# Splitting the shared expert over three stages of a mixture-of-experts block, and working out the overflow table during the expert blocks

**Profiler page.** One profiled execution on the slowest core, in us unless ns is written; L12 is line 12 of the kernel. 1 busy time (PEld: TensorE's weight loads), 2 busy tenths in 40 slices (PEclk: granted clock), 3 DMA queues, 4 the chain that ended last, 5 costly groups with the idle time before them and its releaser, 6 DMA issues. The chain is left out here.

```text
span 2540.0 us, 30442 instructions
## 1 busy us (share of the span) xinstructions
PE 2315.5 (91%) x10562; PEld 1740.4 (69%) x10562; DVE 1566.4 (62%) x2462; ACT 1175.5 (46%) x1854; POOL 299.0 (12%) x223
## 2 busy tenths in 40 slices
PE   5997878999999999983999899999989979999997
PEld 3874664676777767752666578888867756888885
DVE  6975544777777777758555457537555545673673
ACT  5223542666666666644444444324334433442341
POOL 0000000211121111210343000000023310000000
PEclk8996889999999999995999899999999988999998
DMA  7204404899999999956421222222232211323222
GB/s 278 86 14 167 183 4 184 292 364 354 350 357 359 356 352 357 373 211 257 169 71 41 67 92 99 91 96 95 83 139 69 70 46 38 120 91 108 89 80 80
DMA packets 86753, 427.38 MB, mean 168 GB/s; under 512 B 19728, under 2 KB 19856, under 8 KB 51056
## 3 DMA queue, kind: packets, MB, share of 16 engines
q1 hardware_dynamic: 67344, 392.32, 42.5%
q0 software_dynamic: 19296, 33.60, 3.6%
HBM read 415.36 MB, written 38.80 MB: 179 GB/s over the span
## 5 line engine op out<-in xcount | busy, mean ns | idle before, releaser
L1810 DVE TENSOR_TENSOR w_gu_low<-raw,w_gu_high 128x1024 fp32r<-128x1024 f32 x264 | 322.6, 1223 | 121.9 <-ACT w_gu_high L1759 109.2
L1759 ACT ACTIVATE w_gu_high<-raw 128x1024 fp32r<-128x1024 f32 x264 | 279.8, 1060 | 108.5 <-PE banks L1715 107.7
L2739 PE MATMUL banks<-h_high,w_high 128*128 128x512 f32 x704 | 276.1, 392 | 6.0 <-DVE w_low L2836 6.0
L2739 PE MATMUL banks<-h_low,w_high 128*128 128x512 f32 x704 | 275.8, 392 | 0.0
L2739 PE MATMUL banks<-h_high,w_low 128*128 128x512 f32 x704 | 275.7, 392 | 0.0
L1727 PE MATMUL banks<-raw,act_t 128*128 128x512 f32 x528 | 237.6, 593 | 0.9 <-ACT act_t L1782 0.9
L1715 PE MATMUL banks<-w_gu_high,x_t_high 128*128 128x512 f32 x528 | 214.1, 405 | 2.0 <-DVE x_t_low L1817 2.0
L1715 PE MATMUL banks<-w_gu_high,x_t_low 128*128 128x512 f32 x528 | 207.9, 394 | 0.0
L1715 PE MATMUL banks<-w_gu_low,x_t_high 128*128 128x512 f32 x528 | 207.6, 393 | 0.0
L2763 ACT ACTIVATE w_high<-raw 128x2048 fp32r<-128x2048 f32 (+2 forms) x74 | 124.1, 1677 | 150.0 <-PE banks L2749 146.3
L2800 DVE TENSOR_TENSOR w_low<-raw,w_high 128x2048 fp32r<-128x2048 f32 (+2 forms) x74 | 148.2, 2003 | 55.9 <-ACT w_high L2763 55.5
(11 more groups left out here) (461 smaller groups left out, 4672.1 us busy)
## 6 DMA issues: line engine op xcount, KB each, us to landing
raw<-in_w_e SPq DMA_DIRECT2D x198, 1024.0 KB, 10.8
raw<-in_w_up SPq DMA_DIRECT2D x42, 1024.0 KB
w_ada<-in_w_ada_later SPq DMA_DIRECT2D x16, 1024.0 KB
expert_rows<-y_rows SPq DMA_DIRECT2D x16, 1024.0 KB, 12.2
raw<-in_w_down SPq DMA_DIRECT2D x16, 768.0 KB
w_qkv<-in_w_even SPq DMA_DIRECT2D x7, 1536.0 KB
w_qkv<-in_w_odd SPq DMA_DIRECT2D x7, 1536.0 KB
raw<-in_w_down SPq DMA_DIRECT2D x16, 640.0 KB
```

Source lines behind the costliest of these rows:

```text
L1759: act.activation(w_gu[c].high[:].rearrange("p j n -> p (j n)"), ex.chunk(c, s), ACT.Copy).then_inc(gu_high, 1)
L1810: dve.tensor_tensor(w_gu[c].low[:].rearrange("p j n -> p (j n)"), ex.chunk(c, s), w_gu[c].high[:].rearrange("p j n -> p (j n)").bitcast(F3 ...
L2739: mm = pe.matmul(ps[:, 2 * s + c, :], wp[:, at:at + P], hp[:, k, :], start=(k == 0 and i == 0), stop=(k == KT - 1 and i == 2))
```

**Timings so far.**

| | us |
|---|---|
| median of 3 runs | 2546.08 (2539.83 to 2549.18) |
| span of the profiled execution | 2540.0 |
| TensorE busy in it | 2315.5 (91%) |
| VectorE busy | 1566.4 (62%) |
| ScalarE busy | 1175.5 (46%) |
| GpSimd busy | 299.0 (12%) |

**Reference program.**

```python
def _moe_ffn(h, w_router, b_router, we_gate, we_up, we_down, ws_gate, ws_up, ws_down):
    ...
    s = jax.nn.sigmoid((hf @ w_router).astype(jnp.float32))
    _, idx = lax.top_k(s + b_router.astype(jnp.float32), TOP_K)
    s_sel = jnp.take_along_axis(s, idx, axis=-1)
    wts = s_sel / jnp.sum(s_sel, axis=-1, keepdims=True) * ROUTE_SCALE
    ...
    def body(acc, xs):
        rows, rw, e = xs
        xb = hpad[rows]
        y = (jax.nn.silu(xb @ we_gate[e]) * (xb @ we_up[e])) @ we_down[e]
        return acc.at[rows].add(y * rw[:, None].astype(y.dtype)), None
    ...
    shared = (jax.nn.silu(hf @ ws_gate) * (hf @ ws_up)) @ ws_down
    return (acc[:nt] + shared).reshape(B, T, D)
```

**Change tried.** The shared expert's gate and up weights come as four pieces of 128 columns. The gate 0 product and its silu stay in `route`. Gate 1 runs at the head of `experts`, around the first two `find`s, and its silu in block 0. Up 0 runs after the last block of `experts`. Up 1 and the down product, tile by tile, run in `combine`, where the result is added from PSUM. The down weights are loaded behind the stores of the token rows, into a part of `m.x` that is free by then; `amask` uses that part later. The overflow table is worked out one step per block, from block 4 on, on counts that `route` keeps. The clearing of the two gather tiles goes from VectorE in `experts` to GpSimd in `route`.

```diff
 def route(...)
-                for to, name, landed in ((wr, "w_router", wr_in), (wgu, "ws_gu", wgu_in), (wdn, "ws_dn", wdn_in)):
-                    sp.dma_start(to[:].rearrange("p k n -> p (k n)"), d[name]).then_inc(landed, 16)
+                sp.dma_start(wr[:].rearrange("p k n -> p (k n)"), d["w_router"]).then_inc(wr_in, 16)
+                for j in range(4):
+                    sp.dma_start(sh.gu[j][:].rearrange("p k n -> p (k n)"), d["ws_gu"][j]).then_inc(sh.gu_in[j], 16)
                 for b in range(2):
                     for q in range(CH // 2 if b == 0 else CH // 2 - 1):
                         sp.dma_start(ex.whole(q, b), d["w_e"][b, q]).then_inc(ex.pair_in[q][b], 16)
                 for i in range(TT):
                     sp.wait_ge(tr_copied, i + 1)
                     sp.dma_start(scratch["h_rows"][i * P:(i + 1) * P, :], rows[i][:]).then_inc(stored[i % 2], 16)
+                sp.dma_start(sh.down, d["ws_dn"].rearrange("p (k n) -> p k n", k=KT)).then_inc(sh.down_in, 16)
                 for q in stored:
                     sp.wait_ge(q, 16 * 2)
...
-                shared(0)
+                sh.product(pe, m, 0, ps[:, 3, :]).then_inc(gate_made, 1)
...
-                for j in (1, 2, 3):
-                    shared(j)
-                pe.wait_ge(hs_done, 2)
-                ...
+            @block.gpsimd
+            def _(pool):
+                for s in range(2):
+                    pool.memset(sh.x_rows[s][:], 0.0)
...
                 dve.tensor_scalar(m.dest[:], biased[:], 1.0, None, ALU.subtract)
-                own(dve, dve.tensor_scalar(nblk[:, 0, :], count, float(P), None, ALU.is_gt))
-                ...
+                dve.tensor_copy(m.counts[:], count)
+
+class Shared:
+    def __init__(self, m, sb, sem, last_gu):
+        self.gu = [sb(f"ws_gu{j}", [P, KT, P]) for j in range(3)] + [last_gu]
+        self.h, self.down = m.shared_h, m.x[:, :, SEQ:ALLT]
+        self.x_rows = [sb(f"x_rows{s}", [P, D]) for s in range(2)]
+        self.gu_in, self.down_in = [sem(f"ws_gu_in{j}") for j in range(4)], sem("ws_down_in")
+
+    def product(self, pe, m, j, to, ks=range(KT)):
+        pe.wait_ge(self.gu_in[j], 16)
+        return product_of_h(pe, self.gu[j], m, to, ks)
+
+def product_of_h(pe, weights, m, to, ks=range(KT)):
+    for k in ks:
+        mm = pe.matmul(to, weights[:, k, :], m.h[:, k, 0:SEQ], start=(k == 0), stop=(k == KT - 1))
+    return mm

 def experts(...)
         def pairs_of(eng):
+            eng.wait_ge(slots_done, 1)
             return eng.value_load(m.pairs_i[0:1, 0:1], min_val=1, max_val=MAXP)
...
+                sh.product(pe, m, 1, ps[:, BS, :], range(0, 2))
                 find(0)
+                sh.product(pe, m, 1, ps[:, BS, :], range(2, 4))
                 find(1)
+                sh.product(pe, m, 1, ps[:, BS, :], range(4, KT)).then_inc(shared_made, 1)
                 turn(0, 0, 0)
                 blocks(pe, step)
                 pairs = pairs_of(pe)
                 down(Count(pairs, 2, FIRST - 1), 1, Count(pairs, 1, FIRST // 2 - 1))
+                pe.wait_ge(shared_gated, 1)
+                sh.product(pe, m, 2, ps[:, BS, :]).then_inc(shared_made, 1)
...
                     if some(b - 1):
                         silu(b - 1)
+                    else:
+                        act.wait_ge(shared_made, 1)
+                        act.activation(sh.h[:, 1, :], ps[:, BS, :], ACT.Silu).then_inc(shared_gated, 1)
...
+                def count_slots(b):
+                    ins = next(steps_left, None) if b >= 4 else None
+                    if ins is not None:
+                        own(dve, ins)
+                    if b == FIRST - 6:
+                        dve.wait_ge(slots_own, own.n)
+                        dve.sem_inc(slots_done, 1)
...
                     choose(b + 3)
-                for s in range(2):
-                    dve.memset(xg[s][:], 0.0)
+                    if isinstance(b, int):
+                        count_slots(b)
...
                 aim(end - 1, 1, half - 1)
+                dve.wait_ge(shared_made, 2)
+                dve.tensor_tensor(sh.h[:, 0, :], sh.h[:, 0, :], ps[:, BS, :], ALU.mult)

 def combine(...)
                 def add_rows(i):
                     r = rows[i % 2]
-                    for q in range(4):
+                    dve.wait_ge(rows_in[i % 2][0], 16 * (i // 2) + 16)
+                    for q in range(1, 4):
                         dve.wait_ge(rows_in[i % 2][q], 16 * (i // 2) + 16)
-                        if q == 0:
-                            own(dve, dve.tensor_tensor(r[:, 0, :], r[:, 0, :], total[:, i, :], ALU.add))
-                        else:
-                            own(dve, dve.tensor_tensor(r[:, 0:Q, :], r[:, 0:Q, :], r[:, Q * q:Q * q + Q, :], ALU.add))
-                    dve.tensor_tensor(total[:, i, :], r[:, 0, :], r[:, 1, :], ALU.add).then_inc(added, 1)
+                        own(dve, dve.tensor_tensor(r[:, 0:Q, :], r[:, 0:Q, :], r[:, Q * q:Q * q + Q, :], ALU.add))
+                    own(dve, dve.tensor_tensor(r[:, 0, :], r[:, 0, :], r[:, 1, :], ALU.add))
+                    dve.wait_ge(y_made, i + 1)
+                    dve.tensor_tensor(total[:, i, :].rearrange("p (n c) -> p n c", n=2), r[:, 0, :].rearrange("p (n c) -> p n c", n=2),
+                                      ps[:, BD:BD + 2, :], ALU.add).then_inc(added, 1)
...
+                dve.wait_ge(up_made, 1)
+                dve.tensor_tensor(m.shared_h[:, 1, :], m.shared_h[:, 1, :], ps[:, BD, :], ALU.mult).then_inc(gated, 1)
                 for i in range(TT):
                     add_rows(i)
...
+                product_of_h(pe, last_gu, m, ps[:, BD, :]).then_inc(up_made, 1)
+                pe.wait_ge(gated, 1)
+                def shared_y(i):
+                    if i >= 1:
+                        pe.wait_ge(added, i)
+                    ...
+                shared_y(0)
                 for i in range(TT):
+                    if i + 1 < TT:
+                        shared_y(i + 1)
                     turn(i)

 def attention(...)
-        rope, amask = sb("rope", [P, 2, SEQ]), sb("amask", [P, 4, SEQ])
+        rope, amask = sb("rope", [P, 2, SEQ]), m.x[:, :, SEQ:ALLT]
```

More of the change, by code:

```diff
@@ L206, in layouts @@
         "w_e": w_e,
-        "ws_gu": _flat(_kmaj(np.concatenate([ws_gate[0], ws_up[0]], 1))), "ws_dn": _flat(_kmaj(ws_down[0])),
+        "ws_gu": np.stack([_flat(_kmaj(w[:, j * P:(j + 1) * P])) for w in (ws_gate[0], ws_up[0]) for j in range(2)]),
+        "ws_dn": _flat(_kmaj(ws_down[0])),
         **qkv,
@@ L1384, in _, with route @@
                     sum_squares(i)
-def route(m, d, scratch, ex):
+def route(m, d, scratch, ex, sh):
     nc, ps = m.nc, m.ps
@@ L1392, in route @@
     with stack:
-        wr, wgu, wdn = sb("w_router", [P, KT, N_EXP]), sb("ws_gu", [P, KT, 2 * D_EXP]), sb("ws_dn", [P, 2, D])
+        wr = sb("w_router", [P, KT, N_EXP])
         rows = [sb(f"rows{i}", [P, D]) for i in range(TT)]
@@ L1397, in route @@
         mask, top, sums = sb("mask", [P, TT, N_EXP]), sb("top", [P, TT, 8]), sb("sums", [P, 2, TT])
[L1398 to L1401, removed]
+        zero = sb("zero", [P, N_EXP])
         by_expert, warm = sb("by_expert", [P, SEQ]), sb("warm", [P, 1])
         stored = [sem("stored0"), sem("stored1")]
[L1404 to L1407, removed]
+        (wr_in, logits, s_done, own_s, tr_done, tr_copied, mask_done, rank_done, gate_made, half_made, half_copied) = (
+            sem(n) for n in ("wr_in", "logits", "s_done", "own", "tr_done", "tr_copied", "mask_done", "rank_done", "gate_made",
+                             "half_made", "half_copied"))
         B_HALF, B_LOGITS = 0, 7
@@ L1432, in turn @@
                     mm.then_inc(tr_done, 1)
[L1434 to L1439, removed]
                 turn(0)
@@ L1497, in _ @@
                     keep_rows(i)
[L1498 to L1504, removed]
+                act.wait_ge(gate_made, 1)
+                act.activation(sh.h[:, 0, :], ps[:, 3, :], ACT.Silu)
             @block.vector
@@ L1603, in whole, with experts @@
         return self.pair[q][s][:].rearrange("p c n -> p (c n)")
-def experts(m, d, scratch, ex):
+def experts(m, d, scratch, ex, sh):
     nc, ps = m.nc, m.ps
     stack, sb, sem = m.open()
-    BI, BT, BG, BA, BY = 0, 1, 3, 4, 5
+    BI, BT, BG, BA, BY, BS = 0, 1, 3, 4, 5, 7
     GU, FIRST = 4, N_EXP - 2
@@ L1621, in experts @@
         target_i = [sb(f"target_i{s}", [P, 1], I32) for s in range(2)]
-        xg, xt = [sb(f"x_rows{s}", [P, D]) for s in range(2)], Split(sb, "x_t", [P, KT, P])
+        xg, xt = sh.x_rows, Split(sb, "x_t", [P, KT, P])
         sg, a = sb("silu_gate", [P, D_EXP]), sb("act", [P, D_EXP])
@@ L1625, in experts @@
         yb = [sb(f"y_block{s}", [P, D]) for s in range(2)]
+        nblk, ends, zero = sb("nblk", [P, 2, N_EXP]), sb("ends", [P, N_EXP]), sb("zero", [P, N_EXP])
+        passed = sb("passed", [P, NOV, N_EXP])
```

(69 more changed lines are left out.)

**Predicted.** TensorE was taken as the bound where the change acts, by work and then by waiting. Terms -32.5 + 3 + 1.5 + 1.5 = -26.5 took 2546.1 to 2519.5 us, 8 times in 10 between 2508 and 2532.

**Effect.** The edit saved 1.2% of the run time.

The changed kernel took 2514.48 us (median of 4 runs, 2512.06 to 2517.07), the kernel before 2544.10 us beside it (2539.83 to 2549.18): a ratio of 0.9882, 95% interval 0.9866 to 0.9898, 1.2% faster.

The account below looks back on a forecast made before the run.

Parts of the forecast that it names:

- The opening: End of routing: with the shared products out, experts open near 406.5 instead of 439.1, 32.5 us saved.
- the landing of the token rows: End of routing: last transfer, rows stored last with down weights queued behind them, should land at 405 to 407.
- The start of the blocks: Head of experts: one product of 6.9 us hides while first token rows are fetched; taken as 0 with two clears saved.
- The warning about half the clock: Head of experts: the product hides unless the clock is at half after some 5 us of idle TensorE; taken as 0.
- The blocks: Expert blocks: four long table steps use up VectorE's free 2.6 us, may push TensorE by 0.8 us each: +3.
- The end of the blocks and combining: Third product and gating end after the last scatter, +1.5; fourth, gated before VectorE adds rows in combining, +1.5.
- The way to slower: Expert blocks: earlier start and table steps cost 0.5 us in each of 66, adding 33 us, 2552 us; slower 0.03.
- the forecast of -26.5: Whole kernel: sum of -32.5 + 3 + 1.5 + 1.5 us, taking 2546.1 to 2519.5 us.

**Why the prediction was right, and which of its terms were off.**

**The main cause is that the shared products no longer hold the end of routing.** Before, TensorE was the last engine there, on shared products alone until 437.65, and the expert stage opened at 439.36. After, it opens at 410.35, 30.0 us sooner counted from routing's first load, and the whole kernel took 2514.48 us instead of 2544.10; 2519.5 was forecast, between 2508 and 2532. With the overflow table left in routing and the rest of the change in place the kernel took 2520.05 us against 2542.68 for the kernel before; with the table moved and the rest left as before it took 2543.75 us, no change (ratio 1.0001, 0.9992 to 1.0011). So the part with the split carries the gain; about 1.8 us of it belong to the clearing of two tiles, which went to GpSimd with it. The table's move is worth its 5.6 us only behind the split, because VectorE's chain is the next to end: with the table in routing it ended at 417.1 and the experts opened at 418.54.

**The opening: forecast 32.5 us sooner, measured 29.0 in the profiles.** The step that failed was the landing of the token rows, put at 405 to 407. It was read from the transfer engines' busy share (0.64 of 402 to 410), as if the stage could close when the bulk of the bytes had moved. The queue's own wait in the profile before, 17.6 us from 392.2, already said 409.8. After it is 409.0, and the stage opens 1.35 us behind it. Queueing the down weights behind the rows made them land 1.8 us sooner counted from routing's first load (28.9 us instead of 30.7), as two expert loads of 1 MB still lay ahead of them. With these two loads put behind the stores the rows landed at 400.7, 22.9 us from the first load, and the kernel took 2507.84 us. Another 1.0 us is the later start of routing in the profiled execution.

**The start of the blocks: forecast 0, measured -2.9 us.** The forecast set the two saved clears against the product and its clock, without a figure for either. The time from the opening to block 0's turning of its activations went from 21.6 to 18.7 us. With the gate 1 product run in routing, ahead of that stretch, it was 19.1 us. That is 2.5 us less than before: 1.8 us lie ahead of the first find, where VectorE cleared the two gather tiles before (0.91 us each), and the rest between that find and the turning of block 0's token rows (5.1 us instead of 5.9), for which no cause is shown. The warning about half the clock came true, for the first four steps of the product took 3.44 us and four later ones 1.96, but that time bought full clock for the gate and up products of block 0.

**The blocks: forecast +3, measured -0.3 us.** The four table steps of 2.55 us were charged 0.8 us each on TensorE. They cost it nothing: from block 0's turning to the last down product it took 666.9 us both before and with the table's move alone, and 666.6 us both with the whole change and with the table left in routing. TensorE had no wait there: it was busy 78.00 of 78 us over three of the steps. A long step took the place of 1.66 us that VectorE spends waiting for ScalarE in a block without one, and the rest of it was met by slack: the token rows were split at 520.9 and TensorE began the products that use them at 522.3, 1.4 us later.

**The end of the blocks and combining: forecast +1.5 each, measured +2.0 and +2.9.** The product behind the last block and its gating end at 1107.0, behind the last scatter, as foreseen. In combining VectorE's first adding of rows waits for the product and its gating, until 1118.71: 10.39 us into the stage, where before adding began 5.46 us into it. The product took 8.81 us instead of 7.0, at a granted clock of 0.83 over 1108 to 1118. That belongs to this execution: in the profiles of three kernels with the same code there it took 7.11 us at a granted clock of 1.00, and combining lost 1.1 us, near the forecast.

**The way to slower did not come about.** It said that every block would lose 0.5 us, 33 us in all; the blocks lost nothing, as told above.

That the forecast of -26.5 meets the -26.3 of the profiles is luck. The opening was forecast 2.5 us too good even counted from the first load, the start and the blocks 2.9 and 3.3 us too bad, and the profiled execution began routing 1.0 us late and lost 1.7 us to its clock in combining. The medians differ by 29.6 us. The last 1.1 us, lost behind combining, has no cause shown: the four profiled kernels with the split lost 0.6 to 1.1 us there, the one with the table's move alone none. The attention mask now goes into a strided part of another tile, and that wasn't tried alone.

**What to carry to other kernels.**

When work is taken off the engine that ends a stage, list what every other engine and the transfer queue still have to finish there: here, before the change, VectorE's table (415.9) and the token rows (409.8) stood right behind TensorE (437.65), and each bounded what the step before it could give. Read a landing from the wait on it, not from the busy share of the transfer engines. Work put into full blocks costs nothing while the engine that takes it waits there and still ends ahead of its reader: four steps of 2.55 us on VectorE left TensorE without a wait. And look at more than one profiled execution before a loss of a microsecond or two is put down to a change: 1.7 of the 2.9 us lost in combining came from the clock of one execution.

**What the runs showed of the hardware that was not expected.**

The end of the stores is a thin tail. Transfers of before in 40 slices of 400 to 412, GB/s in each:

```profile
GB/s 328 300 191 273 191 287 369 369 410 437 437 396 396 423 396 423 423 423 410 437 410 437 287 96 27 27 27 27 27 27 27 0 0 0 0 0 0 0 0 0
```

The bulk is over at 407.2, yet 27 GB/s, a fifteenth of the rate, goes on until 409.3, and the wait ends at 409.8. The Trainium skill, page "DMA: Bandwidth & Descriptors", section "Anatomy of one DMA — SWDGE (gpsimd) path", puts a fixed cost of about 2 us on a transfer, most of it behind the last byte. Those figures are for transfers that GpSimd issues, and these stores went out over SyncE's queue; here about 0.5 us lies behind the last byte that the trace shows, and the measurement decides.

TensorE fell to half its clock while it waited for the rows. In the profile after it ended its work of routing at 403.2; the granted clock was 1.00 until 406 and 0.50 from 407 on, and the product's first steps at 410.35 came 0.86 us apart on average (3.44 over 4) before full clock returned. With the gate 1 product run in routing, behind the ranks, the 512-column products of block 0 started 0.43 us apart at first and 0.24 later, the two levels of 1.2 and 2.4 GHz. The Trainium skill, page "TensorE: Matmul & The Clock Gate", section "Wait — 56ns, not 53.3ns?", has 426.7 and 215.7 ns from start to start of back-to-back matmuls of 512 columns at these levels. The first agrees with the 0.43 us, the second is a little below the 0.23 to 0.24 us here.

The same wait did not bring the same clock each time. In combining, TensorE began its product 3.0 us behind the end of the product before it, with only two small matmuls just ahead of it, in four profiled executions alike. In three the granted clock stayed at 1.00 and the product took 7.11 us; in the fourth, the one of the change as it stands, it fell to 0.50 by 1110, with the product under way since 1109.26, and the product took 8.81 us.
